# Feed-forward stages with fewer plain weight slabs, low halves made by adding transfers, and other orders on ScalarE and VectorE

## What was changed

- The second, third and fourth feed-forward have 4 plain slabs instead of 5, so one more seven-product slab each.
- The plain slabs from the third on (from the fourth on in the first feed-forward) no longer have their low half made by VectorE. ScalarE writes the negated rounded raw weights over the raw buffer, and a transfer issued by GpSimd reads the slab from HBM once more and adds it, which leaves the low half: 3 such slabs in the first feed-forward, 2 in each other, 9 in all.
- Of the x work, the steps after the first are done ahead of a slab's evacuation, and the last low halves come a slab earlier.
- The totals of the norm stand after three of the eight x chunks of a feed-forward's first slab, not after five.
- At the last slab of a projection stage and in the deep slabs, the next x comes ahead of the split of a slab to come.
- 20 products of ones stand ahead of the first real product, not 12.

```diff
--- before.py
+++ after.py
@@ -216,6 +216,8 @@
         self.const_in = nc.alloc_semaphore("constants_in")
         self.ones_set = nc.alloc_semaphore("ones_set")
         self.stored = nc.alloc_semaphore("stored")
+        self.negated = self.semaphore("slab_negated")
+        self.rest_landed = self.semaphore("slab_rest_landed")
         self.x_in = [nc.alloc_semaphore(f"x_in_{c}") for c in range(KC)]
         parts = sum(self.PARTS) - len(self.PARTS)
         self.first_hi = self.act_done, self.claim("act", parts)
@@ -321,6 +323,22 @@
             self.nc.vector.tensor_tensor(self.wl[:, g % self.RAWS, 0:w], self.raw[:, g % self.RAWS, 0:w],
                                          self.wh[:, g % self.HIGHS, 0:w].bitcast(F32), ALU.subtract) \
                 .then_inc(self.split_done, 1)
+
+    def negate(self, act, g):
+        w = self.order[g][1]
+        self.nc.scalar.activation(self.wl[:, g % self.RAWS, 0:w], self.raw[:, g % self.RAWS, 0:w], ACT.Copy, scale=-1.0) \
+            .then_inc(self.negated, 1)
+
+    def rest(self, pool, g, n):
+        at, w = self.order[g]
+        if n:
+            pool.wait_ge(self.rest_landed, 16 * n)
+        pool.wait_ge(self.negated, n + 1)
+        self.nc.gpsimd.dma_start(self.wl[:, g % self.RAWS, 0:w], self.slabs[at][:, 0:w], accum_op=ALU.add) \
+            .then_inc(self.rest_landed, 16)
+
+    def rest_ready(self, pe, n):
+        pe.wait_ge(self.rest_landed, 16 * (n + 1))
 
     def low_half(self, dve, g, half):
         w = self.order[g][1] // 2
@@ -677,10 +695,13 @@
                 self.norm.norm_scalar(act)
             if len(self.jobs[s]) == 2:
                 r.evac.scalar(self.k, act, self.jobs[s], 0, i)
-            if (s or not self.first) and not (self.split_later and s == len(self.slabs) - 1):
+            last, more = s == len(self.slabs) - 1, s or not self.first
+            if more and not last:
                 self.k.high(act, self.g0 + s + 2)
             if self.jobs[s]:
                 r.evac.scalar(self.k, act, self.jobs[s], len(self.jobs[s]) - 1, i)
+            if more and last and not self.split_later:
+                self.k.high(act, self.g0 + s + 2)
 
     def vector(self, dve):
         k = self.k
@@ -694,10 +715,13 @@
                 r.evac.vector(k, dve, self.jobs[s], n, i)
                 if n == 0 and len(self.jobs[s]) == 2:
                     r.evac.finish(k, dve, self.jobs[s], n, i)
-            if (s or not self.first) and not (self.split_later and s == len(self.slabs) - 1):
+            last, more = s == len(self.slabs) - 1, s or not self.first
+            if more and not last:
                 k.low(dve, self.g0 + s + 2)
             if self.jobs[s]:
                 r.evac.finish(k, dve, self.jobs[s], len(self.jobs[s]) - 1, i)
+            if more and last and not self.split_later:
+                k.low(dve, self.g0 + s + 2)
 
     def tensor(self, pe):
         k = self.k
@@ -1010,7 +1034,7 @@
 
 class LoadX(Stage):
 
-    WARM = 12
+    WARM = 20
 
     def __init__(self, k, x, sources):
         self.k, self.x, self.sources = k, x, sources
@@ -3192,7 +3216,7 @@
 
 
     HALF, BLOCK, COLS = FC // 2, KC // 2, S // 2
-    NORM_AT = 5
+    NORM_AT = 3
     UNITS, LAST = 7, FC + KC
     A11, S1, S2, A12, S3, S4, A22 = range(UNITS)
 
@@ -3201,8 +3225,10 @@
         self.norm, self.sides = Norm(k, x), list(sides)
         for side in self.sides:
             side.of = self
+        self.plain, self.x_from = (6, 1) if first else (4, 0)
+        self.more_from = int(first)
+        self.rest0 = k.claim("rest", self.plain - 2 - self.more_from)
         at_in, at_out = name_at
-        self.plain, self.x_from = (6, 1) if first else (5, 0)
         self.slabs = []
         self.g0 = k.claim("slab", 2 * (self.HALF + KC))
         for half in range(2):
@@ -3240,6 +3266,11 @@
             made = [(k.slab_used, g + 1)] * (2 if kind == "seven" else 1)
         self.slabs.append(Slab(kind, j, g, [Job(k.claim("job"), *m) for m in made]))
 
+    def rest_of(self, s):
+
+        n = s - 2 - self.more_from
+        return self.rest0 + n if 0 <= n and s < self.plain else None
+
     def seven(self, s):
         return s if s < len(self.slabs) and self.slabs[s].kind == "seven" else None
 
@@ -3310,6 +3341,9 @@
             self.k.load(sp, self.g0 + s + 3)
 
     def gpsimd(self, pool):
+        for s, slab in enumerate(self.slabs):
+            if self.rest_of(s) is not None:
+                self.k.rest(pool, slab.g, self.rest_of(s))
         for side in self.sides:
             side.gpsimd(pool)
 
@@ -3335,6 +3369,8 @@
         early = self.first and s < len(k.PARTS)
         if not early:
             pe.wait_ge(k.split_done, slab.g + 1)
+        if self.rest_of(s) is not None:
+            k.rest_ready(pe, self.rest_of(s))
 
         def product(c, i):
             return k.products(k.ps[:, slab.jobs[c].bank, :], w((i * 2 + c) * P), (xh[:, i, :], xl[:, i, :]), i == 0, i == KC - 1)
@@ -3415,9 +3451,14 @@
                 act.wait_ge(k.bank_free, slab.jobs[0].n + 1)
                 a = self.hidden(slab.j, F32)[0]
                 k.nc.scalar.activation(a, a, ACT.Silu).then_inc(k.act_done, 1)
+            if slab.kind == "deep" and slab.j[1]:
+                act.wait_ge(k.bank_free, slab.jobs[0].n + 1)
+                self.next_x.scalar(act, slab.j[0])
             if ahead is None:
                 if self.more(s):
                     k.high(act, slab.g + 2)
+                if self.rest_of(s + 2) is not None:
+                    k.negate(act, slab.g + 2)
             else:
                 self.scalar_ready(act, ahead)
                 self.scalar_second(act, ahead)
@@ -3428,9 +3469,6 @@
                 else:
                     act.wait_ge(k.bank_free, slab.jobs[1].n + 1)
                 k.nc.scalar.activation(self.hidden(slab.j)[0], self.hidden(slab.j, F32)[1], ACT.Copy).then_inc(k.hh_ready, 1)
-            elif slab.j[1]:
-                act.wait_ge(k.bank_free, slab.jobs[0].n + 1)
-                self.next_x.scalar(act, slab.j[0])
             self.scalar_x(act, s, 1)
             if now is not None:
                 self.scalar_seed(act, now)
@@ -3517,6 +3555,8 @@
             if now is not None and slab.kind == "plain":
                 self.vector_enter(dve, s)
                 continue
+            if s > self.x_from:
+                self.vector_x(dve, s, 0)
             if slab.kind == "plain":
                 for job, to in zip(slab.jobs, self.hidden(slab.j, F32)):
                     dve.wait_ge(job.sem, job.value)
@@ -3525,9 +3565,15 @@
                 self.vector_hidden(dve, s)
             else:
                 self.vector_add(dve, s)
-            self.vector_x(dve, s, 0)
+                if slab.j[1]:
+                    self.next_x.vector(dve, slab.j[0])
+            if s <= self.x_from:
+                self.vector_x(dve, s, 0)
             if ahead is not None:
                 self.vector_sums(dve, ahead)
+            elif self.rest_of(s + 2) is not None:
+                dve.wait_ge(k.hi_ready, slab.g + 3)
+                dve.sem_inc(k.split_done, 1)
             elif self.more(s):
                 k.low(dve, slab.g + 2)
             if slab.kind != "deep":
@@ -3539,8 +3585,6 @@
                 self.vector_x(dve, s, 1)
                 dve.wait_ge(k.hh_ready, self.n0 + slab.j + 1)
                 nc.vector.tensor_tensor(hl, product, hh.bitcast(F32), ALU.subtract).then_inc(k.hl_ready, 1)
-            elif slab.j[1]:
-                self.next_x.vector(dve, slab.j[0])
             if now is not None:
                 self.vector_join(dve, now, 0)
             if ahead is not None:
@@ -3639,8 +3683,8 @@
             nc.vector.tensor_tensor(t2, b22, t1, ALU.subtract).then_inc(self.x_made.sem, 1)
             dve.wait_ge(*self.x_made.at(5))
             nc.vector.tensor_tensor(t4, b21, t2, ALU.subtract).then_inc(self.x_made.sem, 1)
-        rest = {(2, 0): ((self.A11, 1), (self.S3, 4)), (2, 1): ((self.S1, 5), (self.S2, 6), (self.A12, 2)),
-                (3, 0): ((self.S4, 3), (self.A22, 7))}
+        rest = {(2, 0): ((self.A11, 1), (self.A12, 2), (self.S4, 3), (self.S3, 4)),
+                (2, 1): ((self.S1, 5), (self.S2, 6), (self.A22, 7))}
         for u, n in rest.get(at, ()):
             dve.wait_ge(*self.x_hi.at(n))
             dve.wait_ge(*self.x_made.at(6))
```

## The program it belongs to

```python
def rms_norm(x, gain, eps=RMS_EPS):
    xf = x.astype(F32)
    y = xf * lax.rsqrt(jnp.mean(xf * xf, axis=-1, keepdims=True) + eps)
    return (y * gain.astype(F32)).astype(x.dtype)

def swiglu_ffn(x, w_in, w_out):          # w_in 1024 x 5632, w_out 2816 x 1024
    gate, up = jnp.split(x @ w_in, 2, axis=-1)
    return (jax.nn.silu(gate) * up) @ w_out

    for l in range(DEPTH):               # DEPTH = 2
        h = h + 0.5 * swiglu_ffn(rms_norm(h, ffn1_norm[l]), ffn1_w_in[l], ffn1_w_out[l])
        ...                              # mixer, cross attention
        h = h + 0.5 * swiglu_ffn(rms_norm(h, ffn2_norm[l]), ffn2_w_in[l], ffn2_w_out[l])
```

## Where the time went without the edit

| what | value |
|---|---|
| median of 3 runs | 3074.25 us (3070.44 to 3074.66) |
| the profiled execution: its time, and its span | 3071.89 us, 3070.1 us |
| TensorE busy | 3037.7 us (99%) |
| VectorE, ScalarE, GpSimd busy | 1990.5 us (65%), 1498.1 us (49%), 150.3 us (5%) |
| chain that ended last | TensorE 92%, VectorE 5%, ScalarE 2%, issue 1%, DMA 0% |
| granted TensorE clock, share of full speed, at 6 to 8, 9 to 12 and 12 to 20 us | 1.00, 0.50, 0.99 |
| seven-product line L3365 on that chain | 22% |

### One profiled run, no edit

The page is one execution under the profiler, slowest core; times in us unless marked ns, Lnnn a source line. Parts: engine busy times, 40 slices in busy tenths (PEclk is TensorE's granted clock), DMA queues, the critical chain, the costliest instruction groups (busy, mean ns, idle before and its releaser), DMA issues.

```text
span 3070.1 us, 45342 instructions
## 1 busy us (share of the span) xinstructions
PE 3037.7 (99%) x19178; PEld 2603.2 (85%) x19178; DVE 1990.5 (65%) x2741; ACT 1498.1 (49%) x2083; POOL 150.3 (5%) x158
## 2 busy tenths in 40 slices
PE   9999999999999999999999999999999999999999
PEld 7999887888789998989887788789998886888777
DVE  7667439855584866758447855576675568554774
ACT  5444436553453544435335653454444558454673
POOL 0000000300000000000000200000000006000150
PEclk9999999999999999999999999999999999999999
DMA  4232321132122322232221122122222220222202
GB/s 158 99 115 99 115 72 66 43 124 83 69 97 90 112 97 102 97 116 96 104 83 69 56 85 109 55 96 97 109 98 101 94 83 29 81 104 83 83 31 88
DMA packets 49545, 275.29 MB, mean 90 GB/s; under 512 B 5312, under 2 KB 8896, under 8 KB 26304
## 3 DMA queue, kind: packets, MB, share of 16 engines
q1 hardware_dynamic: 49344, 272.40, 25.1%
HBM read 270.28 MB, written 2.10 MB: 89 GB/s over the span
## 4 chain that ended last, share of the span: by engine, by line
PE 92%; DVE 5%; ACT 2%; issue 1%; DMA 0%; POOL 0%; DVEq 0%; SPq 0%; ACTq 0%; POOLq 0%
PE banks L346 61%; PE banks L3365 22%; PE banks L2612 1%; PE banks L2653 1%; ACT weights L2993 1%; DVE weights L3041 1%; PE banks L1682 1%; PE banks L1832 1%; PE banks L1648 0%; PE banks L1668 0%; ACT slab_hi L314 0%; DVE weights_turned L3062 0%; PE banks L1845 0%; PE banks L3784 0%; PE banks L1703 0%
## 5 line engine op out<-in xcount | busy, mean ns | idle before, releaser
L314 ACT ACTIVATE slab_hi<-slab_raw 128x2048 fp32r<-128x2048 f32 (+2 forms) x207 | 351.7, 1699 | 638.9 <-PE banks L346 615.0
L346 PE MATMUL banks<-x_hi,slab_hi 128*128 128x512 f32 x1488 | 589.1, 396 | 2.5 <-DVE x_lo L433 2.1
L346 PE MATMUL banks<-x_hi,slab_lo 128*128 128x512 f32 x1488 | 580.2, 390 | 0.0
L346 PE MATMUL banks<-x_lo,slab_hi 128*128 128x512 f32 x1488 | 580.0, 390 | 0.0
L321 DVE TENSOR_TENSOR slab_lo<-slab_raw,slab_hi 128x2048 fp32r<-128x2048 f32 (+2 forms) x203 | 409.6, 2018 | 181.6 <-ACT slab_hi L314 181.4
L3365 PE MATMUL banks<-x_blocks_hi,x_area_parts 128*128 128x256 f32 x1736 | 399.4, 280 | 0.0
L346 PE MATMUL banks<-hidden_parts,slab_hi 128*128 128x512 f32 x1280 | 394.3, 389 | 0.0
L346 PEld LDWEIGHTS banks<-x_hi,slab_hi 128*128 128x128 f32 x1488 | 279.7, 188 | 67.9 <-issue 8.7
L346 PEld LDWEIGHTS banks<-x_lo,slab_hi 128*128 128x128 f32 x1488 | 279.9, 188 | 59.5 <-issue 2.9
L346 PEld LDWEIGHTS banks<-x_hi,slab_lo 128*128 128x128 f32 x1488 | 279.6, 188 | 58.9
L3365 PE MATMUL banks<-x_blocks_hi,slab_lo 128*128 128x256 f32 x1072 | 299.2, 279 | 0.0
(11 more groups left out here) (458 smaller groups left out, 5466.0 us busy)
## 6 DMA issues: line engine op xcount, KB each, us to landing
slab_raw<-slabs SPq DMA_DIRECT2D x195, 1024.0 KB, 4.8
slab_raw<-slabs SPq DMA_DIRECT2D x64, 704.0 KB, 4.0
slab_raw<-slabs SPq DMA_DIRECT2D x16, 640.0 KB, 3.8
h<-xT SPq DMA_DIRECT2D x8, 256.0 KB, 5.8
memory<-memT SPq DMA_DIRECT2D x2, 1024.0 KB, 5.4
out<-h SPq DMA_DIRECT2D x7, 256.0 KB, 4.9
constants<-con SPq DMA_DIRECT2D x1, 1284.5 KB, 9.8
slab_raw<-slabs SPq DMA_DIRECT2D x4, 256.0 KB, 5.2
```

The costliest lines, as they stand in the source:

```text
L314: self.nc.scalar.activation(self.wh[:, g % self.HIGHS, 0:w], self.raw[:, g % self.RAWS, 0:w], ACT.Copy).then_inc(self.hi_ready, 1)
L346: mm = self.nc.tensor.matmul(out, left[a], right[c], start=start and n == 0, stop=stop and n == 2)
```

## Measured

The edit cost 0.52% of the run time.

The changed kernel takes 3089.39 us (median of 4 runs, 3088.24 to 3090.13) against 3072.68 us for the kernel before (median of 4 runs, 3070.44 to 3074.66): a ratio of 1.0052, 95% interval 1.0037 to 1.0067, so it is slower by 16.7 us. The profiled execution's span is 3086.5 us, 16.4 us over that of before.

The account below looks back on a forecast made before the run. The prediction took TensorE, busy for 99% of the span, as the bound. Its terms, -2.8 - 1.2 + 0.9 + 2.0 = -1.1 us, with the before median held to be high, gave 3072 us, within 3067 to 3086 us.

Parts of the forecast that it names:

- no change as the likeliest: Whole kernel: a time within 0.2% of before, given a chance of 0.45, against 0.22 for faster and 0.33 for slower.
- the price of the adding transfer: Plain slabs of the feed-forwards: landing at 6 to 7 us, about 0.5 us for each feed-forward's first, 2 us in all.
- The strongest way to a slower kernel: Feed-forwards: adding transfer lands in 10 us, each of nine opens 2 to 4 us of wait unless one before has; about 3086 us.
- The gain per slab: Three feed-forwards: a slab turned from plain to seven products saves 0.92 us, 2.8 us in all.
- The gain at the start: Kernel's start: more ones fill TensorE's idle time and avoid slow first products at the low clock, saving 1.2 us.
- VectorE's room: Three feed-forwards: x blocks due one slab sooner, dropped low halves give VectorE just the room; 0.3 us of waits each.

## Looking back

### Why the prediction was wrong

The prediction was 3072 us, within 3067 to 3086 us, with no change as the likeliest; 3089.39 us is above the range.

**The main cause of the measured time** is the path by which a plain slab gets its low half. VectorE's subtraction took 2.3 us behind a high half of 1.9 us. The new path is a high half of 1.9 us, a negation of 1.8 us, 0.5 us of issue and a transfer that lands in 7.8 us: 12.2 us from start to first product, where the next slab is wanted 10.9 us after the one before the last is used up. TensorE stood still five times for 11.9 us in all, behind three of these waits the granted clock fell and cost 4.7 us more, and the first products behind each of the five cost 1.3 us in all. Three runs carry this. The transfers put alone into the kernel before made it 22.7 us slower (3094.95 against 3072.28 us), with eight waits of 17.4 us. Half the size, 5.5 us to landing, brought the changed kernel from 3089.4 to 3075.9 us, with 2.8 us of waits on transfers; some 3.1 us of that gain is a stretch of low clock in a mixer that is in the profile of the changed kernel and not in the other. Taken out of the first feed-forward alone, they gave 7.8 us back (3081.55 us). The transfers are not the only obstacle: taken out everywhere, with VectorE making the low halves again, the changed kernel still took 3084.11 us, because then VectorE is late.

**The step that failed is the price of the adding transfer.** The prediction took a landing of 6 to 7 us and, from it, one wait of 0.5 us in each feed-forward, 2 us in all. The waits, the clock behind them and the slower first products came to 17.9 us. Three things were wrong or missing.
- The landing was sized too small; the time left for it was not. Of the 10.9 us between two slabs, ScalarE's late start behind a silu took 0.7 us, the high half 1.9 us, the negation 1.8 us and the issue 0.5 us, which leaves 6.0 us, as the prediction had it. That it came to this is partly luck: it read 1.7 us for each of ScalarE's two passes from a row whose mean mixes three widths of slab, and for full slabs they took 1.9 and 1.8 us. The landing then took 7.8 us where 6 to 7 us were assumed, so the wait was 2.0 us and not 0.5 us in the third and fourth feed-forward, and 1.8 us in the second, where the landing took 7.6 us.
- In the first feed-forward ScalarE was further behind. The norm's factor came at 29.6 us, the first slabs' results were evacuated only then, and the silu that stands ahead of the fourth slab's high half ended so late that this half began at 34.82 us, 3.3 us after the slab two ahead of it was used up at 31.5 us. With VectorE's low half nothing came of that; with a path of 12.4 us it became a wait of 4.81 us, and the next slab had one of 1.30 us.
- A wait of 2 us costs more than 2 us. The clock's fall, which the prediction used for the start, was left out of the price of the new waits. It cost 1.5 to 1.6 us for each of three.

The strongest way to a slower kernel was named with about the right result (3086 us), but from other terms: a landing of 10 us and a wait at up to nine slabs. It was 7.8 us and five waits, and the clock and the mixer made up the rest, so that the result is near is luck.

The DMA page of the Trainium skill, "DMA: Bandwidth & Descriptors", section "SWDGE vs HWDGE vs iDMA", says that a transfer which accumulates has to be issued by GpSimd; this kernel does so, and no run here issues one otherwise. The section "Anatomy of one DMA — SWDGE (gpsimd) path" fits the time of a GpSimd-issued transfer as 2.0 us plus the bytes over 436 GB/s, by which an estimate for 1 MB is 4.4 us. The adding transfer took 7.8 us here, and the measurement decides.

**The gain per slab was right, or somewhat low.** The prediction counted 0.92 us for a slab turned from plain to seven products, 2.8 us in all. A plain slab's 48 products take 10.89 us; seven seven-product slabs took 69.54 us in the changed kernel, 9.93 us each, but only 9.7 us more than six of them before (59.80 us). By that difference 3.5 us were gained in three feed-forwards, and waits of 11.9 us stand against them.

**The gain at the start was right in its place and small in the end.** The prediction counted 1.2 us for more products of ones ahead of the first real one. The idle time ahead of the first product is gone, the clock stayed at 1.00, and the norm's totals came 1.2 us earlier (24.91 against 26.13 us). That is the start's doing alone: in the first feed-forward the totals stand behind 72 products, in the middle of its second slab, in both kernels, and only the later three have them after three chunks of x and not five. But the step that then bound the first feed-forward, the fourth slab's high half, began at 34.82 us instead of 34.96 us. With only the ones, the norm's place and the orders changed, the first seven-product slab began at 75.15 us instead of 76.00 us, and the whole took 3070.9 against 3071.9 us, inside the runs' uncertainty (0.9988 to 1.0007).

**VectorE's room was judged by too little.** The prediction saw that the transfers free VectorE for one plain slab less and allowed 0.3 us of waits in each of three feed-forwards. In the changed kernel no such wait shows; there TensorE stops for a transfer one slab earlier, and the transfers do two of VectorE's low halves. Without the transfers, and with the x work behind the evacuation, it shows: 2.94 us ahead of the first seven-product slab in three feed-forwards, each with a fall of the clock, and 3080.73 us. So none of the ways tried to save the fifth plain slab gained: all by transfer or all by VectorE pays 2 to 3 us of wait, often with some 1.6 us of clock behind it, for about 1 us of gain. Half by each pays some 1.2 us of wait with no fall of the clock, and a later feed-forward then took 115.7 us to the end of its seven-product slabs, against 115.1 us before. Taking the transfers out of the changed kernel and leaving the x work ahead of the evacuation gave 3084.11 us; in the first feed-forward, which has the same six plain slabs as before, that order held results in their banks while VectorE worked on x, and the first seven-product slab began at 77.02 us, against 74.83 us with the order of before.

**What stays open.** The changed kernel's profile has 3.05 us of low clock in the second layer's mixer that the profile before lacks. Two other profiles had it (without the transfers, and with them in three feed-forwards), and five, that of before among them, didn't. It follows a wait of only 0.33 us, and no run here says what decides it. The profile with transfers in three feed-forwards also has a fall at 606.8 us, in the first layer, and 1.6 us more there. So about 3 us of the 16.7 us are not tied to the change by any run. How much of the 7.8 us is the addition and how much GpSimd's issue wasn't separated either; no plain transfer was issued by GpSimd.

### What to carry to other kernels

When work moves from an engine with room in time to a transfer, add up the whole path from what frees the buffer to the first reader (the other half, the preparing pass, the issue, the landing) and hold it against the time between two uses; an engine that is 65% busy can be the shorter path. Measure that price for a transfer that also adds, since the row of a plain load of the same size doesn't give it (4.8 against 7.8 us here). And where a bound of 99% busy is traded for 0.9 us a slab, one wait of 2 us eats the gain of two slabs, and that of three to four when the clock falls behind it.

### What the runs showed of the hardware

- An adding transfer from HBM into SBUF took 7.8 us to landing for 1024 KB and 5.5 us for 512 KB; plain loads took 4.8 us for 1024 KB and 3.9 us for 704 KB. As an estimate, with a line through two points each, that is some 4.6 us per MB on 3.2 us against 2.9 us per MB on 1.9 us.
- Whether the clock falls behind a wait of TensorE isn't settled by the wait's length alone. Behind eleven waits of 1.24 to 1.76 us it stayed up every time; behind twelve of 2.03 to 2.35 us it fell eight times; behind five of 2.94 us and more it fell each time. A fall behind a wait cost 1.5 to 1.6 us of slower products (12.67 to 12.75 us for 48 against 11.16 us behind a wait without a fall), and one at the start 1.4 us. The Trainium skill's page "TensorE: Matmul & The Clock Gate", section "HAM oscillation — how this bites in real kernels", describes products that start at the low clock behind a wait of some 3 to 5 us for a transfer. All five waits here of 2.94 us and more agree, and eight of the twelve shorter ones were followed by the low clock as well.
- With 12 ones and 1.75 us of idle time behind them the clock stayed at 1.00 from 8 to 12 us (the kernel before with the transfers), while in the profile before, with 2.06 us, it was 0.59 there. So what more ones are worth differs between executions.
